# The mLSTM gates of a hybrid decoder layer in four column groups of TensorE

**Profiler page.** One profiled execution on the slowest core, in us unless ns is written; L12 is line 12 of the kernel. 1 busy time (PEld: TensorE's weight loads), 2 busy tenths in 40 slices (PEclk: granted clock), 3 DMA queues, 4 the chain that ended last, 5 costly groups with the idle time before them and its releaser, 6 DMA issues.

```text
span 2273.4 us, 29684 instructions; the slowest of 8 cores (2242.1 to 2273.4 us)
## 1 busy us (share of the span) xinstructions
PE 1778.8 (78%) x9887; PEld 949.4 (42%) x9887; DVE 1341.4 (59%) x3127; ACT 1026.8 (45%) x2156; POOL 863.1 (38%) x927
## 2 busy tenths in 40 slices
PE   4786877588599999999999548758677777776865
PEld 4642633233255555555555224334333333333422
DVE  1164367567367667666666556666757575757664
ACT  0122222221378878877777444443434253535331
POOL 1053456558112112113322245363534444352633
PEclk9998789799799999999999668979887888787987
DMA  9735576832944544444443666545353636463523
GB/s 196 199 123 147 107 163 138 167 108 88 185 125 151 153 156 137 145 141 137 145 122 111 193 195 213 170 141 201 119 205 105 211 121 207 134 216 131 193 100 124
DMA packets 265690, 347.82 MB, mean 153 GB/s; under 512 B 71745, under 2 KB 227521, under 8 KB 255298
## 3 DMA queue, kind: packets, MB, share of 16 engines
q1 hardware_dynamic: 245250, 325.48, 44.7%
q0 software_dynamic: 20288, 20.45, 7.2%
HBM read 258.95 MB, written 108.40 MB: 162 GB/s over the span
## 4 chain that ended last, share of the span: by engine, by line
PE 41%; DVE 13%; DMA 7%; POOL 6%; issue 3%; ACT 3%; SPq 2%; POOLq 0%; DVEq 0%; ACTq 0%
PE ps L65 39%; DMA wr<-wbf_d 4%; POOL m L83 2%; PE ps L68 2%; DVE Cst L89 2%; DVE e L89 2%; DVE bn L101 2%; SPq L110 2%; DVE hg L89 2%; POOL mT L83 1%; DVE xr L83 1%; DMA o_d<-orow 1%; DVE xr L89 1%; DVE mT L83 1%; POOL xr L83 1%
## 5 line engine op out<-in xcount | busy, mean ns | idle before, releaser
L65 PE MATMUL ps<-hB,W 128*128 128x512 bf16 x1536 | 366.3, 382 | 0.0
L83 POOL TENSOR_TENSOR qr<-rt,rt 128x512 bf16<-128x512 f32 x128 | 240.3, 1925 | 230.1 <-DVE rt L83 206.4
L65 PE MATMUL ps<-hT,WA 128*128 128x512 bf16 x1024 | 249.4, 403 | 41.2 <-DVE rt L83 31.8
L71 ACT ACTIVATE Pb<-sm,orow 128x256 bf16<-128x256 f32 (+1 forms) x384 | 182.3, 476 | 73.7 <-DVE orow L92 73.5
L65 PEld LDWEIGHTS ps<-hB,W 128*128 128x128 bf16 x1536 | 145.8, 98 | 152.9 <-issue 3.3
L65 PE MATMUL ps<-yminT,wr 128*128 128x512 bf16 x512 | 133.0, 407 | 73.0 <-DMA wr<-wbf_d 73.0
L86 POOL TENSOR_SCALAR ob<-tnh 128x512 bf16<-128x512 f32 x128 | 98.4, 768 | 231.0 <-ACT tnh L71 218.0
L83 POOL TENSOR_TENSOR rs<-mv,cols 128x4 f32<-128x4 f32 x48 | 11.2, 234 | 456.5 <-DVE mv L104 456.3
L65 PE MATMUL ps<-W,hB 128*128 128x512 bf16 x768 | 182.6, 381 | 0.0
L65 PEld LDWEIGHTS ps<-hT,WA 128*128 128x128 bf16 x1024 | 104.0, 103 | 173.3 <-DVE rt L83 33.3
L83 DVE TENSOR_TENSOR rt<-ps,cosT 128x512 f32<-128x512 f32 x128 | 87.1, 681 | 143.0 <-PE ps L65 110.8
(11 more groups left out here) (170 smaller groups left out, 3649.0 us busy)
## 6 DMA issues: line engine op xcount, KB each, us to landing
wr<-wbf_d SPq DMA_DIRECT2D x56, 1024.0 KB, 6.1
xt<-x SPq DMA_DIRECT2D x32, 512.0 KB, 10.9
xr<-x SPq DMA_DIRECT2D x32, 512.0 KB, 8.9
y<-xr SPq DMA_DIRECT2D x32, 512.0 KB, 2.7
o_d<-orow SPq DMA_DIRECT2D x96, 132.0 KB, 2.2
orr<-o_d SPq DMA_DIRECT2D x24, 528.0 KB, 10.1
stg<-w_ada SPq DMA_DIRECT2D x6, 2048.0 KB, 25.4
q_d<-qr SPq DMA_DIRECT2D x96, 128.0 KB, 1.8
```

Of the source, the lines that this page charges most:

```text
L65: return self.real.matmul(*a, **k) if self.real is not None else Nothing()
L71: return self.real.activation(*a, **k) if self.real is not None else Nothing()
L83: return self.real.tensor_tensor(*a) if self.real is not None else Nothing()
```

**Timings so far.**

- time, two runs: 2289.30 and 2421.62 us
- time of the profiled execution: 2275.21 us
- its span (slowest core; others from 2242.1): 2273.4 us
- busy over the span: PE 78%, DVE 59%, ACT 45%, POOL 38%
- second phase: about 610 to 1257 us
- PE busy, 700 to 900 us: 200.00 us at clock 1.00
- DVE, ACT, POOL busy, 700 to 900 us: 133.88, 160.14, 39.07 us

**Computes.**

```python
xc = silu(causal_conv(x_m, conv_w, conv_b))          # (S, 1024)
qm, km = xc @ w_qm, xc @ w_km                        # per head, 256 x 256
vm = x_m @ w_vm
gates = concat([qm, km, vm]) @ w_if + b_if           # (S, 8): 4 heads, log_i and log_f
```

**Modification.** The gates of two channel tiles are computed together in every second step. Of each AB tile only 32 columns are loaded. The xm and xc matmuls of the even and the odd tile go to column groups 0, 32, 64 and 96, and so to partitions 0 to 31, 32 to 63, 64 to 95 and 96 to 127 of bank 7, each group adding up four matmuls per block. The copy and the transposes are as before; behind them VectorE adds the four groups and the bias in four instructions instead of one. The odd tile's gates come one step after its x_m instead of two.

```diff
-        def gates(b, j):
-            jj = 8 * b + j
-            if j == 0 and b:
-                pe.wait_ge(*v_if.of(b - 1))
-            pe.wait_ge(*v_xc.of(jj))
-            pe.wait_ge(*g_halo.of(b, j, "in"))
-            pe.matmul(bank(7), AB[:, 8 + j, :], xm[jj % 3][:, 3:515], start=j == 0, stop=False)
-            pe.matmul(bank(7), AB[:, j, :], xc[jj % 3][:], start=False, stop=j == 7).then_inc(*p_if.inc(jj))
+        def gates(b, jp):
+
+            for half in range(2):
+                j = 2 * jp + half
+                jj = 8 * b + j
+                if b and j == 0:
+                    pe.wait_ge(*v_if.of(b - 1))
+                pe.wait_ge(*v_xc.of(jj))
+                pe.wait_ge(*g_halo.of(b, j, "in"))
+            for half in range(2):
+                j = 2 * jp + half
+                jj = 8 * b + j
+                for w, (at, rows) in enumerate(((8 + j, xm[jj % 3][:, 3:515]), (j, xc[jj % 3][:]))):
+                    g = 64 * half + 32 * w
+                    ins = pe.matmul(ps[g:g + 32, 7 * 512:8 * 512], AB[:, at, 0:32], rows, start=jp == 0, stop=jp == 3, tile_position=(0, g))
+            ins.then_inc(*p_if.inc(8 * b + 2 * jp + 1))
+            p_if.at[8 * b + 2 * jp,] = p_if.n
...
-            if 2 <= s < 10:
-                gates(b, s - 2)
+            if 2 <= s < 10 and s % 2 == 0:
+                gates(b, s // 2 - 1)
...
-                ve.tensor_tensor(gsb[:, 4 * b:4 * b + 4, :], bank(7).rearrange("p (c g) -> p c g", g=128)[:, :, 0:8],
-                                 bif_bc[:].unsqueeze(1).to_broadcast([P, 4, 8]), ALU.add).then_inc(*v_if.inc(b))
+                gates_ = gsb[:, 4 * b:4 * b + 4, :]
+                for g in range(4):
+                    if g:
+                        ve.wait_ge(*v_if.of(b, g - 1))
+                    ve.tensor_tensor(gates_, bank(7).rearrange("p (c g) -> p c g", g=128)[:, :, 32 * g:32 * g + 8],
+                                     gates_ if g else bif_bc[:].unsqueeze(1).to_broadcast([P, 4, 8]), ALU.add).then_inc(*(v_if.inc(b, g) if g < 3 else v_if.inc(b)))
```

**Outcome.** Change in run time: -0.6%.

| | before | after |
|---|---|---|
| median of all runs | 2288.55 us (20 runs) | 2275.87 us (21 runs) |
| ratio after / before | | 0.994, 95% interval 0.9915 to 0.9965 |
| time and span of the profiled execution | 2275.21 and 2273.4 us | 2279.67 and 2277.9 us |
| second phase, median of the eight cores | 663.6 us | 651.55 us |
| waits of PE, 700 to 1220 us, median of the eight cores | 0.25 us | 1.55 us |

A forecast was written before the change was run, and what follows sets the result against it. TensorE was taken to bound the second phase; a pair's gates falling from 0.86 to 0.6 us gains 0.26 us x 32 = 8 us, so 2282 less 8 is 2274 us, range 2252 to 2299 us.

The forecast's parts named there:

- the class (within 2%): Whole kernel: chance 0.95 of ending within 2%, 0.03 of faster by over 2%, 0.02 of slower by over 2%.
- The bound: Second phase: TensorE sets its time, waiting only 0.3 us from 700 to 1240 us, so saved matmul time is gained.
- The main cause: Gate matmuls on TensorE: four column groups streaming side by side leave 0.215 us per pair; ceiling 20.7 us gained.
- The term that was mis-sized: Gate visit on TensorE: a pair of channel tiles costs 0.6 us against 0.86, gaining 0.26 us x 32 = 8 us.
- two drains: TensorE going to 32 columns and back: it finishes what is in flight each time, 0.165 us each.
- the other starts: Gate matmuls of a pair: the three starts after the first cost an estimated 0.05 us.
- The moved work: Odd tile's gate, one step earlier, right behind its xc: few waits expected, 0.69 us spare.
- the tight step: Step shown in the profile before: xc ends at 1107.26, the gate starts at 1107.95, so 0.69 us are spare.
- The VectorE adds: Three extra adds per block, 0.18 us each: hidden from TensorE except after the last block, about 0.6 us.
- The way to a slower kernel: Gate matmuls: no overlap (0.86 us), two drains (0.33), xc late by 0.5 us; 27 us more, about 2309 us.

**Why the prediction was right, and what it got too small.**

It forecast 2274 us, a gain of 8 us, with 2252 to 2299 us as the range; measured were 2275.87 us and a ratio of 0.994, so a gain of 13.7 us. The direction, the class (within 2%) and the range held. The size of the gain did not: it was about 1.7 times the forecast by the ratio (whose interval is 8 to 19.5 us) and 1.5 times by the 12 us of the phase. That the forecast time lies within 2 us of the measured one is luck: it started from 2282 us, the middle of two runs, where the median before is 2288.55 us, and these 6.5 us too few made up for about 6 us of gain too few.

- **The bound.** The prediction said that TensorE sets the pace of the second phase, so that its time is gained in full. The phase got shorter by 12.05 us (663.6 to 651.55 us, median over cores), where the gates' own rows give 14 us. Held; about 1.3 us went into longer waits for the attention probabilities, which the bound left out. At the longest of them, 2.03 us on core 4, VectorE had waited 4.87 us for a store of the attention results; that shorter steps bring such waits out is likely, but no run isolates it.
- **The main cause.** The four gate matmuls of two channel tiles start within 0.01 us of each other in four column groups and cost TensorE 0.42 us, where they cost 0.86 us one behind the other, and the second phase fell from 663.6 to 651.55 us. It takes the groups and the pairs together: with the same pairs at full width the phase took 664.05 us and the starts were 0.215 us apart; with 32 columns but all in one group they were 0.22 us apart and the phase took 671.1 us; with two groups and one channel tile in each step the two starts fell together and the phase still took 662.9 us.
- **The term that was mis-sized.** The prediction charged a pair 0.6 us: 0.215 of streaming, two drains of 0.165 us each (all that a matmul shows beyond its slot, since the array was taken to finish what is in flight), and an estimated 0.05 us for the other starts. The two changes of shape cost 0.09 us going in and 0.11 us coming out, 0.20 us in place of 0.33, and the other starts 0.01 us. So the pair costs 0.42 us, and 32 x 0.18 us is the 6 us that were missing. By the modelled ends the array did not finish all that was in flight: the next tile starts at 705.60 us, ahead of the modelled end of the last gate matmul at 705.67. At each change of shape the weight load, 0.09 or 0.10 us long, now starts with its matmul instead of ahead of it, so the price may be this load; whether it is, stays open. That the price is one for each visit and not for each matmul was shown with one channel tile in each step and two groups: 0.42 us a visit as well, and no gain.
- **The moved work.** It expected few waits of the odd tile's gate for its xc, with 0.69 us to spare in the tight step. None showed in the waits after, on any core.
- **The VectorE adds.** It expected about 0.6 us at the end of the phase. They cost nothing: on core 4 they end at 1247.35 us, and what reads their result is held until 1248.93 us by a store of the attention results. They were not in the sum.
- **The way to a slower kernel** (no overlap, both drains on top, xc late: 0.83 us more per pair, about 2309 us) did not come: the starts show the overlap, xc was in time, and of its parts only the price of the shape is real, at 0.20 us.

The Trainium skill, page TensorEngine Tiling (Array Packing), section Key Properties, says that changing the tiling mode drains TensorE, while changing only the tile does not. This case's trace agrees in that there is a price, 0.20 us for both changes, and none between the four groups; that it is a drain, no run here shows. The Trainium skill, page TensorE: Matmul & The Clock Gate, section Part 3: Packing small matmuls, has matmuls at different tile positions start about 4 ns apart; the trace agrees, with four within 0.01 us.

**What to carry to other kernels.**

A matmul of 512 moving columns held the array for 0.215 us whether it used 32 or 128 weight columns; where few weight columns are needed, put independent matmuls into different column groups and add up behind. Gather as many as possible into one visit, since each visit between full-width work costs 0.2 us here: two groups save 0.215 us and just earn it back, four save 0.645 us. Price such a change by the distance of starts, never by durations, and judge a gain of half a per cent by the length of the phase on all cores and not by the slowest core of one profile.

**What the runs showed of the hardware.**

- Four matmuls of 32 weight columns and 512 moving columns, in four column groups, stream in the time of one: a second round of four came 0.22 us behind the first, each lasting 0.38 to 0.39 us, where a full-width one lasts 0.38 us.
- Going from 128 to 32 columns and back costs 0.09 and 0.11 us, less than the 0.165 us by which a matmul outlasts its slot. At both changes the weight load starts with its matmul (0.01 and 0.00 us ahead), where it started 0.05 and 0.21 us ahead at full width.
- The same 32-column matmuls in one group cost more than full-width ones: 1.06 against 0.86 us for four, nearly all of it at the two changes.
- After a wait of 2.03 us TensorE ran its next eight full-width matmuls in 3.58 us instead of 1.9, with the granted clock at 0.85 over those 10 us and 1.00 in the 10 us before: the 1.7 us lost behind the wait come close to the wait itself.
